# Diagonal tap matrices loaded per head instead of multiplied out on GpSimd

## What was changed

The host lays out all diagonal matrices as an FP32 input `dgw` of 8 x 128 x 4 x 128, and one DMA per head converts them to BF16 into `dg`. It stands where the four multiplications stood in GpSimd's program, with the same wait on TensorE. The identity and its load are gone.

```diff
-    identf_d = din("identf", [128, 128], F32)
+    dgw_d = din("dgw", [8, 128, 4, 128])
...
-        e.dma_start(out=identf[:], in_=identf_d).then_inc(d_id, 16)
...
             if b == 0:
-                e.wait_ge(p_dg, 4 * (h + 1))
+                e.wait_ge(d_dg, 16 * (h + 1))
                 e.wait_ge(p_zero, 4)
...
-        def diag(h):
-            if h == 0:
-                e.wait_ge(d_id, 16)
-                e.wait_ge(d_vec, 16)
-            else:
+        def load_taps(h):
+            if h > 0:
                 e.wait_ge(pe_f, 10 * h)
-            for k in range(4):
-                e.tensor_scalar(out=dg[:, k, :], in0=identf[:], scalar1=vecs[:, V_CW + k * 8 + h:V_CW + k * 8 + h + 1],
-                                scalar2=None, op0=ALU.mult).then_inc(p_dg, 1)
+            e.dma_start(out=dg[:], in_=dgw_d[h]).then_inc(d_dg, 16)
...
-        diag(0)
+        load_taps(0)
...
-        diag(1)
+        load_taps(1)
...
             if h < 6:
-                diag(h + 2)
+                load_taps(h + 2)
...
+    dgw = np.zeros((8, 128, 4, 128), np.float32)
+    for k in range(4):
+        dgw[:, np.arange(128), k, np.arange(128)] = conv_w[k].reshape(8, 128)
+    shared["dgw"] = dgw
```

More of the change, by code:

```diff
@@ L172, in build_program @@
     o += 3072
-    identf = at("identf_s", [128, 128], F32, o)
     fcm = at("fcm", [128, 256], BF16, o + 512)
@@ L209, in sem @@
         return es.enter_context(nc.semaphore(name))
-    d_vec, d_pos, d_id, d_four = sem("d_vec"), sem("d_pos"), sem("d_id"), sem("d_four")
+    d_vec, d_pos, d_dg, d_four = sem("d_vec"), sem("d_pos"), sem("d_dg"), sem("d_four")
     d_x = [[sem("d_x%d_%d" % (n, i)) for i in range(2)] for n in range(4)]
@@ L237, in build_program @@
     pe_p, pe_q, pe_ny, a_p, a_ny, v_yf = sem("pe_p"), sem("pe_q"), sem("pe_ny"), sem("a_p"), sem("a_ny"), sem("v_yf")
-    pe_f, v_f, p_dg = sem("pe_f"), sem("v_f"), sem("p_dg")
+    pe_f, v_f = sem("pe_f"), sem("v_f")
     pe_g, a_g, a_exp, a_sqg, a_mult = (
@@ L1670 @@
         fc, ctab, stab, alt, midrow = _dft_tables()
-        _CACHE["consts"] = dict(pos=_pos_table(), fc=fc, ctab=ctab, stab=stab, alt=alt, midrow=midrow,
-                                identf=np.eye(128, dtype=np.float32))
+        _CACHE["consts"] = dict(pos=_pos_table(), fc=fc, ctab=ctab, stab=stab, alt=alt, midrow=midrow)
     cst = _CACHE["consts"]
```

## The computation

```python
def depthwise_conv(u, w, b):            # u: (batch, tokens, 1024)
    t = u.shape[1]
    up = jnp.pad(u, ((0, 0), (2, 1), (0, 0)))
    y = b
    for k in range(4):
        y = y + up[:, k:k + t] * w[k]
    return y

h = modulate(rms_norm(x, g_mix), sh1, sc1)      # sh1 .. gt2 from silu(c) @ w_mod
ux, uy, uf, ug = split_in_cols(h @ w_in)        # 1024, 1024, 512, 2048 columns
xc = depthwise_conv(ux, conv_w, conv_b)         # latent tokens (2048) and context (256)
y_lru = bidir_rglru(xc_ctx, xc, ...)            # 8 heads of 128 channels, two scans
x = x + gt1 * branch_merge(y_lru, uy, uf, ug, w_lru_out, w_f_out, w_out)
x = x + gt2 * sq_relu_mlp(modulate(rms_norm(x, g_mlp), sh2, sc2), w1, w2)
return rms_norm(x, g_final)
```

## The kernel as it stood

| what | value |
|---|---|
| time, median of 3 runs | 1064.63 us (1064.29 to 1064.67) |
| the profiled execution's own time | 1064.39 us |
| its span on the slowest core | 1062.8 us |
| spans of the eight cores | 1055.6 to 1062.8 us |
| TensorE busy | 973.6 us, 92% |
| VectorE busy | 550.3 us, 52% |
| ScalarE busy | 496.5 us, 47% |
| GpSimd busy | 161.6 us, 15% |
| of it the 32 diagonal matrices (L1496) | 72.2 us |
| bytes moved in the first three of 40 slices (26.6 us each) | 228, 186, 215 GB/s |

### One profiled run, no edit

The page is one execution under the profiler, slowest core; times in us unless marked ns, Lnnn a source line. Parts: engine busy times, 40 slices in busy tenths (PEclk is TensorE's granted clock), DMA queues, the critical chain, the costliest instruction groups (busy, mean ns, idle before and its releaser), DMA issues.

```text
span 1062.8 us, 14724 instructions; the slowest of 8 cores (1055.6 to 1062.8 us)
## 1 busy us (share of the span) xinstructions
PE 973.6 (92%) x4983; PEld 469.9 (44%) x5070; DVE 550.3 (52%) x754; ACT 496.5 (47%) x679; POOL 161.6 (15%) x166
## 2 busy tenths in 40 slices
PE   2588798999999889998999999999999999999996
PEld 0233433444444434443444444444444444444685
DVE  5588765777887787635467742124212421223224
ACT  3375464988898898712534453003310331023211
POOL 4001110533552300105160010000000000000000
PEclk9589999999999999999999999999999999999998
DMA  9973003344435212692426989902020102002202
GB/s 228 186 215 80 4 13 54 61 72 73 73 61 94 46 30 46 95 235 89 164 99 116 203 175 162 211 5 80 1 80 1 70 10 80 1 2 78 80 2 80
DMA packets 23098, 91.75 MB, mean 86 GB/s; under 512 B 2545, under 2 KB 7282, under 8 KB 15986
## 3 DMA queue, kind: packets, MB, share of 16 engines
q0 software_dynamic: 12960, 45.09, 26.3%
q1 hardware_dynamic: 10066, 45.71, 12.3%
HBM read 119.11 MB, written 16.78 MB: 128 GB/s over the span
## 4 chain that ended last, share of the span: by engine, by line
PE 79%; DVE 7%; issue 6%; DMA 5%; ACT 2%; POOL 1%; DVEq 0%; SPq 0%; ACTq 0%; POOLq 0%
PE bank L634 21%; PE bank L617 21%; PE bank L534 5%; PE bank L592 4%; PE bank L562 4%; PE bank L515 4%; PE bank L579 3%; PE bank L430 3%; DMA wma<-wma 3%; PE bank L411 3%; PE bank L500 3%; PE bank L442 2%; PE bank L523 2%; DMA xb<-x 1%; DVE tm L1239 1%
## 5 line engine op out<-in xcount | busy, mean ns | idle before, releaser
L634 PE MATMUL bank<-hid,w_s 128*128 128x512 bf16 (+1 forms) x1265 | 221.7, 336 | 0.8
L617 PE MATMUL bank<-hT,w_s 128*128 128x512 bf16 x1003 | 221.0, 379 | 1.1
L634 PEld LDWEIGHTS bank<-hid,w_s 128*128 128x128 bf16 x1280 | 125.2, 98 | 96.7
L617 PEld LDWEIGHTS bank<-hT,w_s 128*128 128x128 bf16 x1024 | 100.2, 98 | 122.2 <-issue 2.3
L915 ACT ACTIVATE hid<-bank 128x512 bf16<-128x512 f32 x128 | 76.3, 596 | 133.3 <-PE bank L617 133.2
L1276 DVE TENSOR_TENSOR hid<-hid 128x512 bf16<-128x512 bf16 x128 | 53.6, 425 | 141.4 <-ACT hid L915 141.3
L1496 POOL TENSOR_SCALAR dg<-identf_s,vecs 128x128 bf16<-128x128 f32 x32 | 72.2, 2266 | 40.1 <-PE bank L442 32.5
L515 PE MATMUL bank<-hT,wg_s 128*128 128x512 bf16 x249 | 60.8, 387 | 5.3 <-ACT g2b L865 3.9
L592 PE MATMUL bank<-mg,wout_s 128*128 128x512 bf16 x251 | 58.0, 386 | 5.7 <-DVE xp L1251 4.3
L562 PE MATMUL bank<-hT,wg_s 128*128 128x512 bf16 x250 | 55.7, 379 | 2.3 <-ACT g L881 2.1
L430 PE MATMUL bank<-hT,wx 128*128 128x512 bf16 x250 | 57.4, 379 | 0.3
(11 more groups left out here) (165 smaller groups left out, 1247.1 us busy)
## 6 DMA issues: line engine op xcount, KB each, us to landing
w_s<-w POOLq DMA_DIRECT2D x16, 1024.0 KB, 28.8
xb<-x SPq DMA_DIRECT2D x8, 1024.0 KB, 11.8
wmb_s<-wmb POOLq DMA_DIRECT2D x16, 512.0 KB, 6.4
xp<-x SPq DMA_DIRECT2D x8, 1024.0 KB, 9.7
x_scr<-xp SPq DMA_DIRECT2D x8, 1024.0 KB, 9.6
wma<-wma POOLq DMA_DIRECT2D x4, 1024.0 KB, 20.3
x2a<-x_scr SPq DMA_DIRECT2D x4, 1024.0 KB, 6.7
x2b<-x_scr SPq DMA_DIRECT2D x4, 1024.0 KB, 9.2
```

Of the source, the lines that this page charges most:

```text
L617: ins = e.matmul(banks[W1B[i % 4]][:], lhsT=w1[:, ff, k, :], rhs=hT[:, b, k, :], start=k == 0, stop=k == 7)
L634: ins = e.matmul(banks[W2B[i % 3]][:, 0:cs.stop - cs.start], lhsT=w2[:, j, f, :], rhs=hid[:, f, cs], start=f == 0, stop=f == 31)
```

## Timing with the edit

The edit hardly moved the run time (-0.33%).

| | before | after |
|---|---|---|
| time, median of 20 runs each | 1064.90 us | 1061.36 us |
| ratio, 95% interval | | 0.9967, 0.9955 to 0.9979 |
| span of the profiled execution, slowest core | 1062.8 us | 1059.0 us |
| spans of the eight cores | 1055.6 to 1062.8 us | 1051.2 to 1059.0 us |
| GpSimd busy | 161.6 us | 93.5 us |

The changed kernel is 3.5 us (0.33%) faster. The two medians are over all 20 runs, while the ratio leaves out the slow runs, one of the kernel before (1162 us) and three of the changed one (1093 to 1197 us, the cores of one die at a lower granted clock). The table of stages shows where. Its values are medians over the eight cores of one profiled execution of each kernel, worked out from the start times of GpSimd's load issues in each core's timeline and from the first product of the MLP.

What follows compares the result with a forecast made beforehand. The prediction took TensorE to bound the stretch the change touches. 1064.6 - 2.4 (modulation block's wait) - 0.3 (identity gone) + 0.3 (first tap load) = 1062.2 us, range 1059.0 to 1065.0.

Steps and rivals of the forecast that it cites:

- The wait that was named: Head h = 5: TensorE reaches the modulation block early and waits 2.8 us for it, as it was issued at 353.90.
- The matrices are never awaited, and VectorE gains nothing: Heads: matrices finished about 20 us ahead of their convolution, new load in time too; VectorE's 2304-column multiplication 2.55 us either way.
- TensorE's waits in the heads are fractions of a microsecond, but for this one: Per-head stages: TensorE runs from product to product, waiting fractions of a microsecond, with one exception of 2.8 us.
- The block is issued 2.4 us earlier and the wait is 2.4 us shorter: Head h = 5: without the diagonal group, the modulation block goes out 2.4 us earlier, shortening TensorE's wait by 2.4 us.
- Issued 2.4 us earlier, it takes 2.4 us off that wait, and all of it reaches the end: Head h = 5: the modulation block's earlier issue saves 2.4 us of kernel time, as TensorE stays the bound.
- The start: 0.3 us gained by the identity, 0.3 us lost by the first tap load: Start: dropping the 64 KB identity gains about 0.3 us; the 256 KB tap load costs up to 1.3, counted 0.3.
- The route to a slower end: Start: tap load delays token blocks 1.3 us, more Fourier products at lower clock, some 5 us lost: 1067.2 us; slower 0.11.

## Afterwards

### Why the prediction was right, and in which step it was not

Forecast were 1062.2 us, in a range of 1059.0 to 1065.0, with faster as the likeliest outcome; measured were 1061.36 us, ratio 0.9967 (0.9955 to 0.9979). The gain is 3.5 us, not the 2.4 us of the sum. The wait that was named is the one that gave the gain. That the time came out so near is partly luck, as two terms were off in opposite directions: the shorter wait was counted 0.6 us too high, and 1.7 us behind it were left out.

**The main cause.** GpSimd issues weight loads in program order, and in head 5 the load of a modulation block stood behind 11.15 us of multiplications. With these gone it goes out 1.95 us earlier. TensorE's wait for it fell from 2.8 to 1.0 us (medians of eight cores), and the first products behind it run at full clock. The stage with this wait went from 36.87 to 33.38 us, and that is the whole gain. Moving this one group of multiplications behind the load, with nothing else changed, took the kernel to 1061.23 us.

**The matrices are never awaited, and VectorE gains nothing.** Right. The loads of the matrices landed 3.0 to 4.4 us after their issue (the median of each core), against the 2.9 us taken from the gate weights, and still long before their use. The stretch of heads 1 to 4 took 173.76 us with and without the multiplications, and VectorE was busy 550.3 and 551.1 us. GpSimd alone paid for working beside VectorE: the same four multiplications took 11.15 us in one place and 2.33 us some microseconds later. In the first place VectorE ran a scan of 4.97 us and three more instructions with two inputs, in the second only casts, and the multiplication beside the scan took 5.3 us. The Trainium skill, GPSIMD Engine Reference, section "1. Specifications", says that GpSimd's interfaces to on-chip memory are shared with VectorE, with contention beside VectorE instructions that have two inputs there. These durations fit that, but no run here isolated the cause.

**TensorE's waits in the heads are fractions of a microsecond, but for this one.** Not quite: it also waited 3.90 us for ScalarE in head 0, and 1.17 and 1.89 us for VectorE ahead of head 7. All three are there after the change as well, so they did not touch the result.

**The block is issued 2.4 us earlier and the wait is 2.4 us shorter.** Both were counted too high. The issue moved by 1.95 us, from 17.30 to 15.35 us behind the head of the iteration. The 2.4 us had the first of the three loads go out the moment the last gate product ends; after the change it went out 0.54 us behind that (at 349.85 us, the product ending at 349.31). The wait shrank by 1.8 us in the median. On six cores 0.6 to 1.6 us of it were left, as the block's product began 8.0 to 8.9 us after the issue there, against 7.8 to 8.6 us before.

**The step that failed: "Issued 2.4 us earlier, it takes 2.4 us off that wait, and all of it reaches the end".** The sum priced a wait of TensorE at its own length. A term was missing: behind the 2.8 us wait the eight products of the next group took 3.29 us instead of 1.89, and the next two 0.91 instead of 0.59, at a granted clock of 0.55. That is 1.4 + 0.3 = 1.7 us beside the wait. 1.8 + 1.7 = 3.5 us, by which the stage became shorter. With TensorE given other products during that wait, so that the block still came as late, the stage became 1.7 us shorter and seven of eight cores kept the full clock. The trace of the kernel before shows such a loss in another place too: in head 0 sixteen products behind a wait of 3.90 us took 5.30 us on seven cores, and 3.61 us on the eighth. The prediction named the clock as a danger at the start of the kernel, but did not look for it at the one wait the sum rested on.

**The start: 0.3 us gained by the identity, 0.3 us lost by the first tap load.** Too small to tell. Without the identity's load the first weight loads were issued at 13.8 instead of 14.3 us (medians). The last token block landed 1.4 us later in the changed kernel. But kernels without a tap load there had it as late or later, and a changed kernel with the tap load issued after that block took 1060.51 us, ratio 0.9965, which is no different. The route to a slower end, a later start at the lower clock, did not occur.

### What to carry to other kernels

An engine that computes little but issues the loads is on the path through its program order: look at what stands behind its computation, and whether it can stand ahead. Here moving one group of multiplications behind three load issues gave the whole 3.5 us, with no new input and no loads added. Measure such a shift from a point that the change leaves alone. Price a wait of TensorE with what follows it: read the durations of the first products behind it against the same products elsewhere, as the wait of 2.8 us took 4.5 us of TensorE's time. Then look for the next wait: with this one gone a product waited 0.38 us for ScalarE, and by the shortest stage measured, 33.0 us, at most 3.9 of the 4.5 us could be had.

### What the hardware showed that I had not expected

- A wait of 2.5 to 3.2 us was followed by products at the lower clock on all eight cores (groups of 3.16 to 3.56 us against 1.89). Waits of 0.6 to 1.6 us in the changed kernel were followed by it on none. But one core showed it behind 1.39 us, right after 1.89 us of products at full rate. And in head 0 the same wait and the same sixteen products read, before on cores 4 and 6:

```profile
171.52 5.30 PE L515 MATMUL bank<-hT,wg_s 128*128 128x512 bf16 x16 [3.90 <-ACT g2b L865]
```

```profile
170.49 3.61 PE L515 MATMUL bank<-hT,wg_s 128*128 128x512 bf16 x16 [3.90 <-ACT g2b L865]
```

  So the length of one wait alone does not decide; what else does, these runs leave open.
- The same four multiplications on GpSimd took 2.33 us or 11.15 us, by where they stood beside VectorE's work; the one beside the scan took 5.3 us, the shortest of all 0.59 us. VectorE's multiplication over 2304 columns took 2.55 us with and without GpSimd at work.
